# Rotary embedding: exchanging rows by a lane shuffle on VectorE instead of a permutation product on TensorE

## What was changed

For the mixture and for C, the step `rotate` becomes `rotate_within`. The exchange of rows is a `stream_shuffle` on VectorE, which applies one permutation of 32 lanes to each group of 32 partitions: the first 16 lanes exchange their halves, the other 16 stay. It writes into `s1`, and the multiplication by the sine then works in place there. TensorE has no part in these tiles any more, and no PSUM bank is taken. The rows 32 to 47 and 96 to 111 are now exchanged too, where the table of the sine holds zeros. The first block keeps its product.

```diff
+    def rotate_within(key, src, src_after, dst_op, dst_i, dst_home, dst_free, s0, s1):
+
+        p.add("rotate_within", *key, buf=(src, s0, s1), before=src_after, before_bank=p.take(s1, ("hi", dst_op, dst_i), ("lo", dst_op, dst_i)),
+              before_tmp=p.take(s0, ("rot_add", *key)))
         p.free[src] = (("swapped", *key), ("rot_cos", *key))
         p.split(dst_op, dst_i, dst_home, s1, (("rot_add", *key),), dst_free)
...
             if kind != "v":
-                p.later(3, lambda s=s, kind=kind: rotate(
+                p.later(3, lambda s=s, kind=kind: rotate_within(
                     (prefix, n, kind), s, (("turn_in", prefix, n, kind),), prefix + kind, n, dst[kind == "k"], dst_free,
-                    "swap_rot", s0, s1()))
+                    s0, s1()))
...
+    ROT_LANES = [8, 9, 10, 11, 12, 13, 14, 15, 0, 1, 2, 3, 4, 5, 6, 7, *range(16, 32)]
...
             elif s.kind == "rotate":
                 q.wait_ge(("load", "mats"), *s.before_bank, *s.before)
-                pe.matmul(bank, SWAPS[s.arg[0]], ap(s.buf[0]), start=True, stop=True).then_inc(*up("mm_done", "swapped", *s.key))
+                pe.matmul(bank, swap_half, ap(s.buf[0]), start=True, stop=True).then_inc(*up("mm_done", "swapped", *s.key))
...
+            elif s.kind == "rotate_within":
+                src, s0, s1 = s.buf
+                q.wait_ge(*s.before, *s.before_bank)
+                dve.stream_shuffle(ap(s1), ap(src), ROT_LANES).then_inc(*up("dve_value", "swapped", *s.key))
+                q.wait_ge(("swapped", *s.key), ("sin", "a" if s.key[0] == "ab_" else "c"))
+                dve.tensor_tensor(ap(s1), ap(s1), sin_t, ALU.mult).then_inc(*up("dve_value", "rot_sin", *s.key))
                 q.wait_ge(("rot_sin", *s.key), ("rot_cos", *s.key))
                 dve.tensor_tensor(ap(s1), ap(s1), ap(s0), ALU.add).then_inc(*up("dve_value", "rot_add", *s.key))
```

More of the change, by code:

```diff
@@ L153, in tensor_reduce, with stream_shuffle @@
     def tensor_reduce(self, *a, **k):
+        return self
+    def stream_shuffle(self, *a, **k):
         return self
@@ L383, in rotate @@
               arg=(matrix, dst_op, dst_i))
+        p.free[src] = (("swapped", *key), ("rot_cos", *key))
+        p.split(dst_op, dst_i, dst_home, s1, (("rot_add", *key),), dst_free)
+    def rotate_within(key, src, src_after, dst_op, dst_i, dst_home, dst_free, s0, s1):
+        p.add("rotate_within", *key, buf=(src, s0, s1), before=src_after, before_bank=p.take(s1, ("hi", dst_op, dst_i), ("lo", dst_op, dst_i)),
+              before_tmp=p.take(s0, ("rot_add", *key)))
         p.free[src] = (("swapped", *key), ("rot_cos", *key))
@@ L1102, in program @@
     psum = [ctx.enter_context(nc.psum_tensor(f"bank{i}", [P, S], F32)) for i in range(8)]
-    ident, ones, ones_head, swap_half, swap_rot = (mats[:, i, :] for i in range(len(MATS)))
-    SWAPS = {"swap_half": swap_half, "swap_rot": swap_rot}
+    ident, ones, ones_head, swap_half, _ = (mats[:, i, :] for i in range(len(MATS)))
+    ROT_LANES = [8, 9, 10, 11, 12, 13, 14, 15, 0, 1, 2, 3, 4, 5, 6, 7, *range(16, 32)]
     cos_t, sin_t, rstd = cos_sb[:, :], sin_sb[:, :], rstd_sb[:, :]
@@ L1600, in vector_program @@
                 _, s0, s1 = s.buf
-                table = [("load", "rope1")] if s.key[0] in (0, 1) else [("sin", "a" if s.key[0] == "ab_" else "c")]
-                q.wait_ge(("swapped", *s.key), *table, *s.before_tmp)
+                q.wait_ge(("swapped", *s.key), ("load", "rope1"), *s.before_tmp)
                 dve.tensor_tensor(ap(s1), bank, sin_t, ALU.mult).then_inc(*up("dve_value", "rot_sin", *s.key))
+                q.wait_ge(("rot_sin", *s.key), ("rot_cos", *s.key))
+                dve.tensor_tensor(ap(s1), ap(s1), ap(s0), ALU.add).then_inc(*up("dve_value", "rot_add", *s.key))
+            elif s.kind == "rotate_within":
[4 more added lines that the diff above has]
+                dve.tensor_tensor(ap(s1), ap(s1), sin_t, ALU.mult).then_inc(*up("dve_value", "rot_sin", *s.key))
                 q.wait_ge(("rot_sin", *s.key), ("rot_cos", *s.key))
@@ L1904, in pool_program @@
                             *(signal("pool_value", "zero_v_part", i, k) if (i, k) != (1, 1) else signal("pool_value", "zero_v")))
-            elif s.kind == "rotate":
+            elif s.kind in ("rotate", "rotate_within"):
                 src, s0, _ = s.buf
-                table = [("load", "rope0")] if s.key[0] in (0, 1) else [("cos", "a" if s.key[0] == "ab_" else "c")]
-                q.wait_ge(*s.before, *table, *s.before_tmp)
+                table = ("load", "rope0") if s.kind == "rotate" else ("cos", "a" if s.key[0] == "ab_" else "c")
+                q.wait_ge(*s.before, table, *s.before_tmp)
                 pool.tensor_tensor(ap(s0), ap(src), cos_t, ALU.mult).then_inc(*signal("pool_value", "rot_cos", *s.key))
```

## What the kernel has to compute

```python
A_ROT = A_HEAD_DIM // 4          # 16
C_ROT = C_HEAD_DIM // 4          # 16

def apply_rope(x, cos, sin, rot):
    ...
    half = rot // 2
    x1, x2, rest = x[..., :half], x[..., half:rot], x[..., rot:]
    return jnp.concatenate([x1 * c - x2 * s, x2 * c + x1 * s, rest], axis=-1)

qa = apply_rope(h[..., :o1].reshape(shape_a), cos_a, sin_a, A_ROT)      # mixture
ka = apply_rope(h[..., o1:o2].reshape(shape_a), cos_a, sin_a, A_ROT)
...
q = apply_rope(h[..., :C_QK].reshape(B, S, C_HEADS, 2, C_HEAD_DIM), cos_c, sin_c, C_ROT)
k = apply_rope(h[..., C_QK:2 * C_QK].reshape(B, S, C_HEADS, 2, C_HEAD_DIM), cos_c, sin_c, C_ROT)
```

## Baseline

| what | value |
|---|---|
| median of 3 runs | 2656.89 us (2656.59 to 2659.54) |
| the profiled execution: time / span | 2656.71 us / 2655.4 us |
| PE (TensorE matmul) busy | 2457.4 us, 93% of the span |
| DVE (VectorE) busy | 1104.9 us, 42% |
| ACT (ScalarE) busy | 1065.7 us, 40% |
| POOL (GpSimd) busy | 1136.1 us, 43% |
| PE's share of the chain that ended last | 70% |
| DVE's share of that chain | 11% |
| mean granted TensorE clock | 0.958 of full speed |

### One profiled run, no edit

How to read it: one execution, slowest core, us unless ns; L and a number is a source line. 1 busy time by engine, 2 the same in 40 slices (tenths; PEclk the granted TensorE clock), 3 DMA queues, 4 the chain that set the end, 5 groups by cost and what they waited for, 6 DMA issues and landing times.

```text
span 2655.4 us, 28275 instructions
## 1 busy us (share of the span) xinstructions
PE 2457.4 (93%) x10820; PEld 1956.7 (74%) x10820; DVE 1104.9 (42%) x1795; ACT 1065.7 (40%) x1704; POOL 1136.1 (43%) x570
## 2 busy tenths in 40 slices
PE   5989995898999998998778999999999998999999
PEld 4667774787888876676556888888767776888887
DVE  4656355233113234454553423224467754312134
ACT  3443245533233333435443433333456644423233
POOL 5322344455444445323344344444444434444452
PEclk8999998898999999999889899999999998999999
DMA  3111221222333222111001233332211111333331
GB/s 128 40 29 44 89 71 56 88 88 84 100 102 99 96 88 78 50 36 56 24 16 66 85 98 99 102 95 72 83 55 56 56 52 62 106 99 95 98 100 57
DMA packets 57013, 198.95 MB, mean 75 GB/s; under 512 B 6448, under 2 KB 6832, under 8 KB 56880
## 3 DMA queue, kind: packets, MB, share of 16 engines
q1 hardware_dynamic: 55584, 194.87, 23.3%
q10 hardware_dynamic: 1296, 2.27, 0.2%
HBM read 195.02 MB, written 2.10 MB: 74 GB/s over the span
## 4 chain that ended last, share of the span: by engine, by line
PE 70%; DVE 11%; ACT 10%; POOL 5%; issue 3%; DMA 1%; DVEq 0%; ACTq 0%; POOLq 0%; SPq 0%
PE bank L1188 21%; PE bank L1190 21%; PE bank L1189 21%; PE bank L1194 2%; DVE stats_sb L1734 1%; POOL t_tiles L1928 1%; DVE t_tiles L1686 1%; POOL w_lo L1869 1%; ACT w_hi L1363 1%; ACT t_tiles L1480 1%; DVE pt_lo L1566 1%; PE bank L1331 1%; DVE t_tiles L1728 1%; PE bank L1249 1%; DMA m_tiles<-in_p 1%
## 5 line engine op out<-in xcount | busy, mean ns | idle before, releaser
L1869 POOL TENSOR_TENSOR w_lo<-w_raw,w_hi 128x1024 fp32r<-128x1024 f32 x238 | 571.5, 2403 | 765.7 <-ACT w_hi L1363 748.1
L1869 POOL TENSOR_TENSOR mask_lo<-w_raw,mask_hi 128x1024 fp32r<-128x1024 f32 x121 | 292.7, 2420 | 326.5 <-ACT mask_hi L1363 319.9
L1188 PE MATMUL bank<-a_hi,w_hi 128*128 128x512 f32 x998 | 403.0, 404 | 23.6 <-POOL a_lo L1896 13.1
L1189 PE MATMUL bank<-a_lo,w_hi 128*128 128x512 f32 x998 | 394.3, 395 | 0.0
L1190 PE MATMUL bank<-a_hi,w_lo 128*128 128x512 f32 x998 | 393.9, 395 | 0.0
L1188 PE MATMUL bank<-h_hi,w_hi 128*128 128x512 f32 x864 | 348.4, 403 | 10.2 <-issue 5.1
L1189 PE MATMUL bank<-h_lo,w_hi 128*128 128x512 f32 x864 | 339.2, 393 | 0.0
L1190 PE MATMUL bank<-h_hi,w_lo 128*128 128x512 f32 x864 | 339.1, 392 | 0.0
L1363 ACT ACTIVATE w_hi<-w_raw 128x1024 fp32r<-128x1024 f32 x226 | 237.1, 1051 | 214.6 <-PE bank L1190 182.7
L1188 PEld LDWEIGHTS bank<-a_hi,w_hi 128*128 128x128 f32 x998 | 190.8, 191 | 66.7 <-issue 27.6
L1190 PEld LDWEIGHTS bank<-a_hi,w_lo 128*128 128x128 f32 x998 | 190.7, 191 | 41.5
(11 more groups left out here) (308 smaller groups left out, 3917.4 us busy)
## 6 DMA issues: line engine op xcount, KB each, us to landing
w_raw<-in_weights SPq DMA_DIRECT2D x359, 512.0 KB, 3.5
x_resid<-in_x ACTq DMA_DIRECT2D x8, 256.0 KB, 9.2
out<-x_resid SPq DMA_DIRECT2D x8, 256.0 KB, 2.1
m_tiles<-in_p SPq DMA_DIRECT2D x6, 256.0 KB, 3.1
t_tiles<-in_mask SPq DMA_DIRECT2D x4, 256.0 KB, 3.4
mats<-in_mats SPq DMA_DIRECT2D x1, 320.0 KB, 8.2
cos_sb<-in_rope SPq DMA_DIRECT2D x1, 256.0 KB, 9.0
sin_sb<-in_rope SPq DMA_DIRECT2D x1, 256.0 KB, 9.6
```

The lines of the kernel that those rows point to most:

```text
L1188: pe.matmul(out, w_parts[0], x_parts[0], start=start, stop=False)
L1189: pe.matmul(out, w_parts[0], x_parts[1], start=False, stop=False)
L1869: pool.tensor_tensor(lo, raw[:, x % RAW_SLOTS, :], f32(hi), ALU.subtract).then_inc(*signal("w_rest", "w_lo", x))
```

## Forecast, written ahead of the run

TensorE was taken to set the pace in the mixture and C. Of the 20.6 us taken from it, 6 us in the mixture and 8.5 us in C were counted, 14.5 us together, giving 2642.5 us, range 2633 to 2654 us.

## On the chip

The kernel now needs 0.82% more time.

| | before | after |
|---|---|---|
| median, with range, 4 runs each | 2658.22 us (2656.59 to 2661.95) | 2680.74 us (2677.28 to 2682.3) |
| ratio to before, 95% interval | | 1.0082 [1.0066, 1.0098] |
| span of the profiled execution | 2655.4 us | 2676.0 us |
| PE busy | 2457.4 us | 2452.5 us |
| DVE busy | 1104.9 us | 1126.2 us |

A forecast was written before the change was run, and what follows sets the result against it.

The forecast's parts named there:

- 24 x 0.86 us = 20.6 us leave the critical engine: Mixture (8 tiles) and C (16): each permutation product taken off TensorE saves 0.86 us, 6.9 us and 13.8 us.
- A busy share of 79 us in 80: C: TensorE, busy 79.04 and 75.63 of 80 us, was said to set the pace.
- The shuffle costs 0.69 us of a VectorE that has room: Mixture and C: one added shuffle per tile, 0.69 us, 16.6 us in all; VectorE half idle, or three quarters busy in C.
- the granted clock of 0.98 to 1.00: Mixture and C: TensorE's clock in the profile before the change, stated with its busy times.
- The other side as it was named: C: shuffle and successors ahead of softmax hold TensorE 1.5 us per tile, 24 us lost, near 2660 us; slower: 0.10.

## Looking back

### Why the prediction was wrong

The prediction was 2642.5 us, with 2633 to 2654 us as its range; the kernel took 2680.74 us against 2658.22 us before, so the direction was wrong.

**The main cause.** In C, TensorE was full, but it did not set the pace alone. Each head also makes a round through GpSimd (cosine), VectorE (sine, sum, softmax passes), ScalarE (split of the rotated k, then the squares of the output) and back to TensorE (sums of the squares), and this round was as long as TensorE's work: 29.6 us a head, with TensorE waiting 0.8 us in it on average. The change took work from TensorE, which shortened nothing, and put work into the round. Each head then took 32.5 us. In single heads at a granted clock of 1.00 the parts can be told apart: 29.5 us with the product removed and nothing added, 30.27 us with the shuffle writing to PSUM, 30.7 us with all passes of the change (in two kernels, one with the product kept but unread, one with TensorE's wait filled by unread matmuls). So of the 2.9 us some 0.8 us are the shuffle, some 0.4 us the place of its result, and 1.8 us go with the clock, which fell after the longer wait; the missing product gave back 0.1 us. By the profiled executions C lost 18.1 us in all, of which 11.8 us in the four heads that these numbers are from, and the mixture 3.1 us.

**"24 x 0.86 us = 20.6 us leave the critical engine": the step that failed first.** The sum took each of 24 products off TensorE as time saved. Their size was right as far as the rows show, but TensorE was not the only path. With the product removed and nothing put in its place the kernel took 2663.83 us, a ratio of 1.0014 [1.0005, 1.0024]; with the changed kernel's product put back on TensorE it took 2680.16 us, as slow as without it. At full clock a head of C took 29.5 us without its two products and 29.6 us with them. A busy share of 79 us in 80 was read as "this engine alone sets the pace". What spoke against it stood in the same trace: TensorE's wait for the squares came once in every head, and the chain of waits left TensorE in some heads for the round through the other three engines. Both are signs that a second path is about as long as the first.

**"The shuffle costs 0.69 us of a VectorE that has room": right in size, wrong in weight.** It took 0.73 us. But a VectorE that is busy three quarters of the time is not free where a shuffle stands between the last softmax pass and the split that ScalarE waits for. Against the kernel without product and shuffle, a shuffle that writes to PSUM took the ratio from 1.0014 to 1.0044, some 8 us for 24 shuffles of 0.7 us that were mostly to fit into idle time.

**The term that was missing: where the sine's pass reads.** The product left the exchanged tile in PSUM, the shuffle leaves it in SBUF, and the prediction took the sine's pass as unchanged. With both inputs in SBUF it collides with GpSimd: within one head of C the cosine took 1.70 us instead of 1.27 us, and the sine's pass took up to 1.1 us instead of 0.69 us. With the shuffle writing to PSUM both were back at their old times and the kernel took 2671.28 us, a ratio of 1.0044 against 1.0082. The Trainium skill, in "SBUF — State Buffer", section "SBUF: two separate sides", says that a VectorE operation with two SBUF inputs and a GpSimd operation that reads SBUF lock each other out of a shared pair of ports, for the whole instruction. These runs agree: a sine's pass of C that began during GpSimd's pass over a weight chunk took 0.8 to 2.8 us with two SBUF inputs, and ended 0.55 us after GpSimd's pass however early it had begun; with one input in PSUM it took 0.69 us. The collision is not the whole cause: given to the kernel before alone, with the product still there, it cost a ratio of 1.0017 [1.0003, 1.0032]; without product and shuffle it cost the step from 1.0014 to 1.0068.

**The clock.** The prediction took the granted clock of 0.98 to 1.00 as given. In C it fell to 0.91 and 0.94, and the rows show what went ahead: a wait of 2.90 us before the sums, after which the granted clock was 0.52 for about 7 us and matmuls took 0.63 us instead of 0.39 us. Before the change the same wait was 0.48 us and no slow matmuls followed. TensorE's busy time fell only from 2457.4 to 2452.5 us, though some 20 us of products had gone: the remaining matmuls ran slower. The lower clock lengthens the head itself: with the product removed and nothing added a head took 29.5 us at a granted clock of 1.00 and 30.4 us at 0.94. So the absence of work on TensorE did cost some time, through the clock.

**The other side as it was named** (1.5 us per tile of C, ending near 2660 us) named the right engine, VectorE with its passes ahead of the softmax, and came out too low: it credited 20.6 us to TensorE, of which the runs show nothing, and it had neither the collision nor the clock.

What stays open: how much of the loss at the first tiles of the mixture and of C (3.1 us over the mixture, 4.6 us in C), where TensorE's wait for ScalarE's copy of v grew from 0.5 to 3.8 us in the mixture, is the clock and how much the longer chain; no run separated the two there. The split of a head's 2.9 us rests on one profiled execution of each kernel; that filling the wait makes the whole kernel faster is not shown, since its ratio of 1.0069 [1.0054, 1.0084] overlaps that of the change.

### What to carry to other kernels

An engine that is busy 99% of a stage can still share the lead with a round through the other engines; look for a short wait of it that comes back in every period, and for a chain that leaves it, before counting work taken from it as gain. A cheap test is to remove the work and put nothing in its place: here that run alone, at a ratio of 1.0014, would have shown that there was nothing to win. When a pass moves from one engine to another, price also where its result now lies, since the next pass may then collide with a third engine there, as the sine's pass did with GpSimd.

### What the runs showed of the hardware

A lane shuffle of 128x512 in float32 on VectorE took 0.73 us from SBUF to SBUF and 0.69 us from SBUF to PSUM, against 0.69 us for a multiplication of the same size; the instruction that loads its lane table took 5 to 16 ns beside it. The Trainium skill, in "VectorE: DVE Perf Modes", section "The perf-mode tier table", lists, for 2048 elements, about 2400 ns for a shuffle of bf16 and 2293 ns for an elementwise operation on two float32 tensors. For a shuffle of float32 it gives the same mode and no time. The ratio of those two figures, 1.05, is close to that of 0.73 to 0.69 us here.

A multiplication on VectorE with both inputs in SBUF, begun while GpSimd's pass over 128x1024 was running, took up to 2.81 us for 0.68 us in C (in the kernel before with the sine's source moved to SBUF), and GpSimd's pass behind it up to 1.76 us for 1.27 us. In the change and in four variants of it and of the kernel before, every such multiplication in C ended 0.54 to 0.55 us after GpSimd's pass, however early it had begun. Reading one input from PSUM instead, no such pass of C took over 0.693 us.

TensorE ran at a granted clock of 0.52 for about 7 us after a wait of 2.90 us, and adding three matmuls that nobody reads to that wait made each head 1.8 us shorter. Shorter waits were not safe: with the change's product kept but unread, waits of 1.1 to 1.6 us before the sums were followed by a fall of the clock in three heads of five.
